# Sample attention over the key/value caches: one matmul per sequence and key/value group

### What does this kernel compute?

```python
def _sink_attend(q, k, v, valid, sinks):
    s = jnp.einsum('...qkgd,...skd->...kgqs', q, k).astype(jnp.float32) * (HEAD_DIM ** -0.5)
    s = jnp.where(valid, s, -jnp.inf)
    sink = jnp.broadcast_to(sinks.astype(jnp.float32).reshape(N_KV, GQA, 1, 1), s.shape[:-1] + (1,))
    p = jax.nn.softmax(jnp.concatenate([s, sink], axis=-1), axis=-1)[..., :-1]
    return jnp.einsum('...kgqs,...skd->...qkgd', p.astype(v.dtype), v)

def _swa_sample(q, k_all, v_all, kpos, qpos, sinks):
    Bd, T = q.shape[:2]
    qg = q.reshape(Bd, T, N_KV, GQA, HEAD_DIM)
    dist = qpos[:, None] - kpos[None, :]
    valid = (dist >= 0) & (dist < WINDOW)
    o = _sink_attend(qg, k_all, v_all, valid, sinks)
    return o.reshape(Bd, T, Q_W)
```

### What does the change do?

For each sequence and key/value group, the 4 heads that share the keys are grouped. In the scores, the two heads of one parity go into one matmul of 8 columns (2 heads by 4 tokens) for each of the two partition halves. In the attend step all 4 heads go into one matmul of 16 columns. The work on ScalarE, VectorE and GpSimd, the order of the steps and the semaphores are the same.

```diff
             for b in range(8 * part, 8 * part + 8):
-                for h in range(8):
-                    par, hq = h % 2, h // 2
-                    e.matmul(ps[:, 6 + par, hq * 64 + b:hq * 64 + 64:16], lhsT=kTc[par * 64:par * 64 + 64, b, h // 4, :],
-                             rhs=qT[par * 64:par * 64 + 64, hq, b:64:16], start=True, stop=True, skip_group_check=True)
+                for g in range(2):
+                    for par in range(2):
+                        s4 = ps[:, 6 + par, 0:256].rearrange("p (h q) -> p h q", h=4)
+                        e.matmul(s4[:, 2 * g:2 * g + 2, b:64:16], lhsT=kTc[par * 64:par * 64 + 64, b, g, :],
+                                 rhs=qT[par * 64:par * 64 + 64, 2 * g:2 * g + 2, b:64:16], start=True, stop=True,
+                                 skip_group_check=True)
...
             for b in range(8 * part, 8 * part + 8):
-                for h in range(8):
-                    i = e.matmul(ps[0:65, 4, h * 64 + b:h * 64 + 64:16], lhsT=vaugc[:, b, h // 4, :],
-                                 rhs=PT[:, h % 2, (h // 2) * 64 + b:(h // 2) * 64 + 64:16], start=False,
-                                 stop=(b == 15 and h == 7), skip_group_check=True)
+                for g in range(2):
+                    o5 = ps[0:65, 4, :].rearrange("p (h u q) -> p u h q", h=4, u=2)
+                    p5 = PT[:, 0:2, 0:256].rearrange("p u (h q) -> p u h q", h=4)
+                    i = e.matmul(o5[:, :, 2 * g:2 * g + 2, b:64:16], lhsT=vaugc[:, b, g, :],
+                                 rhs=p5[:, :, 2 * g:2 * g + 2, b:64:16], start=False,
+                                 stop=(b == 15 and g == 1), skip_group_check=True)
```

### What does the profiler show before the change?

The page is one execution under the profiler, slowest core; times in us unless marked ns, Lnnn a source line. Parts: engine busy times, 40 slices in busy tenths (PEclk is TensorE's granted clock), DMA queues, the critical chain, the costliest instruction groups (busy, mean ns, idle before and its releaser), DMA issues.

```text
span 1273.3 us, 24349 instructions; the slowest of 8 cores (1267.4 to 1273.3 us)
## 1 busy us (share of the span) xinstructions
PE 1238.8 (97%) x8268; PEld 712.2 (56%) x8268; DVE 689.0 (54%) x1290; ACT 371.5 (29%) x748; POOL 274.4 (22%) x395
## 2 busy tenths in 40 slices
PE   5899999999999999999999999999999999999997
PEld 2556544666546655665565466555555565565663
DVE  2744433444444456667466566775656665743344
ACT  3311200111202243443144344433433433310112
POOL 1111000100111222333133233332322311311102
PEclk9999999999999999999999999999999999999999
DMA  9166624645578912243888346469413373474462
GB/s 245 36 141 149 131 54 127 136 109 133 106 138 213 252 50 53 76 106 59 216 180 195 68 96 124 73 135 240 106 38 56 82 149 58 96 191 121 92 99 99
DMA packets 50590, 153.76 MB, mean 121 GB/s; under 512 B 6216, under 2 KB 9672, under 8 KB 50312
## 3 DMA queue, kind: packets, MB, share of 16 engines
q0 software_dynamic: 29664, 92.29, 39.9%
q1 hardware_dynamic: 17928, 58.57, 13.1%
q10 hardware_dynamic: 2880, 1.36, 0.5%
HBM read 190.92 MB, written 34.61 MB: 177 GB/s over the span
## 4 chain that ended last, share of the span: by engine, by line
PE 93%; DMA 2%; issue 2%; DVE 2%; ACT 0%; POOL 0%; DVEq 0%; ACTq 0%; POOLq 0%
PE ps L413 49%; PE ps L431 25%; PE ps L454 8%; PE ps L604 5%; PE ps L400 1%; PE ps L611 1%; PE ps L506 1%; DMA gus<-keep 1%; DMA gfms<-gfm 1%; PE ps L448 1%; PE ps L594 1%; PE ps L518 1%; DMA gus<-wgu 1%; PE ps L492 0%; PE ps L556 0%
## 5 line engine op out<-in xcount | busy, mean ns | idle before, releaser
L413 PE MATMUL ps<-hT,gus 128*128 128x384 bf16 (+1 forms) x3520 | 559.4, 316 | 5.6 <-DMA gus<-wgu 2.4
L413 PEld LDWEIGHTS ps<-hT,gus 128*128 128x128 bf16 x3520 | 341.7, 98 | 201.5 <-issue 12.4
L431 PE MATMUL ps<-wds,hid 128*128 128x512 bf16 (+1 forms) x1276 | 286.8, 379 | 1.2 <-DVE xres L1006 1.2
L731 ACT ACTIVATE th<-ps 128x384 f32<-128x384 f32 (+1 forms) x264 | 125.0, 473 | 543.1 <-PE ps L413 533.3
L983 DVE SCALAR_TENSOR_TENSOR th<-th,ps 128x384 f32<-128x384 f32 (+1 forms) x264 | 139.8, 529 | 242.5 <-ACT th L731 241.9
L431 PEld LDWEIGHTS ps<-wds,hid 128*128 128x128 bf16 (+1 forms) x1276 | 123.5, 99 | 142.4 <-issue 4.4
L1316 POOL TENSOR_TENSOR stat<-stat,mhalf 128x1 f32<-128x1 f32 x121 | 81.8, 677 | 469.8 <-DVE stat L939 455.0
L1006 DVE SCALAR_TENSOR_TENSOR xres<-ps,xres 128x512 f32<-128x512 f32 x140 | 96.5, 689 | 155.5 <-PE ps L431 155.5
L992 DVE TENSOR_TENSOR hid<-ps,th 128x384 bf16<-128x384 f32 (+1 forms) x220 | 116.8, 531 | 31.2 <-PE ps L413 18.6
L413 PE MATMUL ps<-wreg,gus 128*128 128x384 bf16 x704 | 118.2, 326 | 3.3 <-DVE wreg L960 3.3
L454 PE MATMUL ps<-wreg,hTm 128*128 128x512 bf16 (+1 forms) x552 | 115.2, 352 | 0.0
(11 more groups left out here) (113 smaller groups left out, 777.1 us busy)
## 6 DMA issues: line engine op xcount, KB each, us to landing
gus<-wgu POOLq DMA_DIRECT2D x70, 512.0 KB, 6.6
wds<-wd POOLq DMA_DIRECT2D x60, 384.0 KB, 7.1
gus<-keep POOLq DMA_DIRECT2D x40, 512.0 KB, 4.9
keep<-gus SPq DMA_DIRECT2D x29, 512.0 KB, 4.9
xres<-xin SPq DMA_DIRECT2D x18, 512.0 KB, 13.0
yout<-xres SPq DMA_DIRECT2D x17, 512.0 KB, 3.4
aside<-xres SPq DMA_DIRECT2D x12, 512.0 KB, 5.7
xres<-aside SPq DMA_DIRECT2D x12, 512.0 KB, 10.3
```

The lines of the kernel that those rows point to most:

```text
L413: i = e.matmul(ps[:, b, 0:w], lhsT=gus[q % 3][:, half + kc * 128: half + (kc + 1) * 128], rhs=hT_cols(st, st + w)[:, kc, :], start=(kc == ...
L431: i = e.matmul(ps[0:cols, b, :], lhsT=hid_cols(c, j * P, j * P + cols), rhs=wds[m][:, c, :], start=(c == 0), stop=(c == HC - 1))
L731: e.activation(out=th[n % 2][:, 0:w], in_=ps[:, RING_NO["g", n] % 3, 0:w], func=AF.Tanh, scale=0.5).then_inc(S["a_th"], 1)
```

### How long did it take before?

| what | value |
|---|---|
| time, median of 3 runs | 1274.74 us |
| profiled span, slowest core (all cores) | 1273.3 us (1267.4 to 1273.3) |
| TensorE matmul busy | 1238.8 us, 97% of the span, 8268 instructions |
| VectorE, ScalarE, GpSimd busy | 54%, 29%, 22% |
| chain that ended last, by engine | PE 93%, DMA 2%, issue 2%, DVE 2% |
| chain, L413 (gate/up) and L431 (down) | 49% and 25% |
| score matmuls over the caches (L533) | 128, from 1044.2 to 1048.7 us |
| attend matmuls over the caches (L556) | 128, from 1055.1 to 1063.7 us |

### Did it help?

New time over old: 0.9953, so close to no change.

The changed kernel takes 1269.14 us (median of 4 runs, 1268.19 to 1269.58), the kernel before 1274.74 us: 5.6 us less, a ratio of 0.9953 with a 95% interval of 0.9941 to 0.9965.

A forecast was written before the change was run, and what follows sets the result against it. The prediction took TensorE to bound the kernel where the change acts. About 4.0 us from fewer short matmuls and 1.7 us from the clock, together 5.7 us off core 1, led to 1269.2 us, range 1267.5 to 1271.6.

The forecast's parts named there:

- The price is the instruction's, not the columns': Score and attend matmuls over the cache: at unchanged 15 and 35 ns each, 4.2 us off; about 4.0 expected.
- The forecast's other sum, 2.9 us: Score and attend matmuls at the 30 and 47 ns of 64-column neighbours: scores save 0, attend 2.9 us.
- The rival, a cost that goes with the scattered columns: Score and attend matmuls cost twice and four times as much, saving nothing; with another clock drop 1276.4 us; slower: chance 0.03.
- No new wait: Between scores and attend, exponentials and masks cause no new TensorE wait, as two gate/up groups stay between; no size given.
- The clock: Gate/up group between the attend blocks: the clock drop on some cores probably goes, 1.7 us, two chances in three.
- Which cores set the time: Cores with the clock drop have the longest spans; core 5 at 1271.1 us becomes about equal to core 1 at 1273.3 - 5.7.
- the two terms of the forecast: In the sample attention stage: about 4.0 us from fewer score and attend matmuls, 1.7 us from the clock drop going.

### Why was the prediction nearly right, and what it had wrong?

The main cause, outright: the stage of the sample attention is bound by TensorE, and its matmuls over the caches are so short that their price is that of the instruction. Grouping the heads takes away 160 of 256 of them, worth about 4.0 us on every core; shortening the attend blocks also takes away a drop of the clock, worth 1.7 us on the cores that had it. From a core's first score matmul to its end, the kernel before takes 227.4 us without the drop and 229.1 with it, the changed kernel 223.2 to 223.6 on all eight cores. Predicted were 1269.2 us, measured 1269.14 for 1274.74.

**The price is the instruction's, not the columns'.** The forecast let a score matmul keep its 15 ns and an attend matmul its 35 ns with two and four times the columns, which gives 4.2 us, and expected about 4.0. This step held. A score matmul took 0.94 / 64 = 15 ns with 4 columns and 0.52 / 32 = 16 ns with 8. An attend matmul took 2.13 / 64 = 33 ns with 4 columns and 0.53 / 16 = 33 ns with 16 (second block; the first block is 0.12 us longer in both kernels). So the scores went from 1.88 to 1.04 us, 0.84 off where 0.92 were forecast by an unchanged price, and the attend from 4.38 to 1.18 us, 3.20 off. The sum is 4.04 us.

Such means of a block hold its start as well; the starts of single matmuls in the traces are sharper. Attend matmuls start 34 ns apart with 4 columns and with 16; score matmuls start in pairs, one for each half of the partitions, with a pair every 27 ns at 4 columns and at 8. The forecast's other sum, 2.9 us, took the price from neighbouring matmuls with 64 columns, read as 30 and 47 ns from blocks of only eight; that reading was off, as these too start 32 ns apart by the pair and 33 ns apart one by one. Each matmul brings a weight load of its own in both kernels (8268 of each before, 8108 after), so the price is that of the two together; which of them sets it was not separated. The grouped scores alone shortened a core's way from its first score matmul to the end by about 0.8 us, the grouped attend alone by 3.2 us, both on cores without the drop. The rival, a cost that goes with the scattered columns, would have left the blocks at 0.94 and 2.2 us; it falls. The Trainium skill, "TensorEngine Tiling (Array Packing)", section "Instruction Overhead", says that a matmul with a free dimension of 1 has the same latency as one with 60. In what such matmuls cost one behind the other, the trace agrees between 4 and 16 columns, at 33 ns each.

**No new wait.** The forecast was that TensorE would wait for no other engine once its matmuls were shorter. This step held. The groups between scores and attend stand without idle time in both kernels, and what comes after the stage runs as matmul after matmul: the end of TensorE's chain moved from 1264.84 to 1259.20 us. That is 5.64 us: to within 0.03 us it is 4.04 + 1.70 less the 0.13 us by which this execution's slowest core came later to its first score (1044.36 for 1044.23).

**The clock.** The forecast was that the drop between the attend blocks would go, with two chances in three and a worth of 1.7 us. (It set 4.30 us from the chain of waits beside 2.76 us from the timeline, which counts the overlap with the neighbours too; in the chain core 0's group takes 2.62 us.) The drop went on all eight cores: the gate/up group between the blocks took 4.30 us on core 1 before, at a mean granted clock of 0.53, and takes 2.60 after, at 1.00. That it hangs on the unbroken blocks was only argued then; a kernel with all 128 attend matmuls of before, but in four blocks of 1.1 us with half a gate/up group between them, shows it. It had the drop on no core of its profiled execution, and its way from the first score matmul to the end was 227.3 to 227.6 us with the attend work unchanged at 4.3 us; its time was 1273.0 us beside 1274.71 of the kernel before on the same chip. With the grouped scores and the attend as before, the drop stood on five of eight cores. In both kernels that have it, it followed only the first of the two long blocks; after the second the gate/up group took 2.62 us on every core, so a long block is not enough by itself. The Trainium skill, "TensorE: Matmul & The Clock Gate", section "What's actually happening", says that the gate passes either the whole 2.4 GHz or half; the trace agrees, with 1.00 in one stretch and 0.53, mostly half, in the other.

**Which cores set the time.** This step failed in part. The prediction took the drop to be why cores 1, 2 and 7 had the longest spans, and let core 1 come down to about core 5 at 1273.3 - 5.7 = 1267.6 us. The drop accounts for 1.7 us of what sets them apart; the rest is when a core comes to the stage, which varies by some 4 us within one execution (1040.08 to 1044.23 us before) and from one execution to the next. Core 1 ended at 1264.4 us after, 8.9 less, as it also came 3.1 us earlier to its first score (1041.09 for 1044.23); the slowest was core 7 at 1267.6. A late core without the drop, such as core 5 before (1271.1 us), caps what the drop's removal gives to the time of the slowest core. In the profiled executions it came out at the full 5.7 us because a late core with the drop set the end before, and a core as late set it after. So the two terms of the forecast held, but that its time was met to 0.06 us is luck: the executions of the changed kernel alone spread over 1.4 us (1268.19 to 1269.58), and with only the attend grouped, where the drop was gone just as well, three of six executions took over 1271 us, each with one late core of lower mean clock.

### What carries over to other kernels?

Where a stage is a run of matmuls with a few columns each, count instructions, not columns: heads or queries that share a stationary operand belong in one matmul, through a strided view of several free dimensions if need be, which cost nothing here (33 ns for 4 columns with one stride, 33 ns for 16 spread over four heads). Look at the full-size group that follows such a block as well, on every core, since its length may hide a clock drop that belongs to the block; if the short matmuls can't be merged, spreading them between large ones took the drop away without less work. To judge a change of a few us on several cores, measure each core from one and the same instruction to its end.

### What did the runs show of the hardware that was not expected?

The clock fell while TensorE was busy without a break (3.20 of 3.20 us busy at 0.53): an engine that never waited was slowed here, right after 64 matmuls of 4 columns in a row (2.25 us). It fell on 3 of 8 cores in the kernel before and on 5 of 8 with the grouped scores alone, with the same instructions on each. When a core comes to the stage doesn't sort them: cores 5 and 7 of the kernel before started their scores at 1043.69 and 1043.72 us of their spans, and only core 7 had the drop. Why on those cores and not on the others was not tried and stays open.

Score matmuls that alternate between partitions 0 to 63 and 64 to 127 took 16 ns each; all of one half and then all of the other took 27 ns. By turns the two halves start 3 to 4 ns apart, so each works at its own 27 ns. The Trainium skill, "TensorE: Matmul & The Clock Gate", section "Part 3: Packing small matmuls — row/col tiling", says that a weight load overlaps a running matmul only when it goes to another row group. The trace doesn't bear that out so sharply: with one half at a time, nearly every load starts 1 to 2 ns after the start of the matmul ahead of it on the same half, whose record lasts 173 ns, though the ends of matmuls are modelled in these records.
